# A two-layer encoder step on one core: one head's values, its copies and its operands moved in the first attention

## The chip, the cores and the metric

The kernel runs on one core of a Trainium2 chip. The core has a matrix engine (TensorE, PE in the profile; its weight loads are PEld), a vector engine (DVE), a scalar engine (ACT), GpSimd (POOL) and a queue that issues transfers (SyncE, SP). Each engine works through its own list of instructions in order; semaphores are the only thing that holds one engine for another. The metric is the device time of one execution in microseconds (us), as the median of several.

## The reference, cut to what matters

Two layers over 592 tokens (512 prompt, 64 sample, 16 meta tokens), 1024 channels, all in float32. Layer 0 is an attention with a forget bias, 16 heads of 64 channels; layer 1 is a latent attention. Each layer ends in a squared-ReLU MLP. The change touches layer 0's attention, of which this is the core:

```python
def fox_block(q, k, v, f_q, f_k, mask):
    logits = jnp.einsum('bqhd,bkhd->bhqk', q, k).astype(jnp.float32) * FOX_SCALE
    decay = jnp.transpose(f_q, (0, 2, 1))[..., :, None] - jnp.transpose(f_k, (0, 2, 1))[..., None, :]
    logits = jnp.where(mask, logits + decay, NEG)
    p = jax.nn.softmax(logits, axis=-1).astype(v.dtype)
    return jnp.einsum('bhqk,bkhd->bqhd', p, v)
...
    x = x + o.reshape(bsz, t, FOX_WIDTH) @ w_o_a[l]
x = x + sq_relu_mlp(rmsnorm(x, norm_ffn[l]), w_up[l], w_down[l])
```

The prompt rows attend to themselves and the meta tokens; the 64 sample rows attend to a cache of 256 keys and to themselves. Results have to come out with float32 accuracy, so each operand is split into a high and a low part in a matrix-engine format, and each product is made of two or three products of the parts.

## The kernel before, in words

**Order by hand.** There is no scheduler: each engine's list is written out in its own block, and semaphore counts tie the blocks together. The first attention is a software pipeline over heads, one `fox_step(h)` on each of PE, ACT and DVE. A step h works on three heads at once:

- head h: its scores. The query rows are cut in five tiles, u = 0 to 4 (four of 128 prompt rows, with 144, 272, 400 and 528 keys, and one of 80 sample and meta rows with 336 keys). PE makes the scores (`scores(h, c, u)`), DVE their negated row maximum (`row_max`, L1537, written to `nmx`), ACT the exponential (`exp`, L1071, written to `prob`), DVE the reciprocal of the sum (`recip`, L1543), POOL the scaling (`normalise`, L801).
- head h-1: its probabilities are transposed on PE in six groups (`p_turn`, L2194 and L2187), copied from PSUM by ACT as the high part (`turned`, L1081, `pth`) and subtracted by DVE as the low part (`turned`, L1553, `ptl`). At the end of the step PE starts its product with the values: `weighted_v(h-1, 0, ...)`, the first 256 query rows.
- head h-2: the rest of its product with the values, `rest(h, 1)`, `rest(h, 2)` (the other 256 prompt rows) and `rest(h, 3)` (sample and meta rows), L2238, L2240, L2245 and L2247. When `rest(h, 3)` is done, ACT copies the output to `oh` (L1093) and the correction to `corr`, which is a part of `sq` (L1096), and DVE subtracts (`out`, L1566, shown as `sq<-ps,oh`). `weighted_v(h-1, 0)` writes the same two PSUM banks, so it waits for both copies of head h-2.

"Tile three" in the words of the change is the tile u = 2, with 400 keys. The steps 0 and 1 have no head h-2. Steps 2 to 13 are loops on ACT and DVE; steps 14 and 15 stand behind them with the same order, and step 15 has in addition the first conversion of the output projection's weights (`wo_high(0, 0)` on ACT, L966, behind the exponential of tile 0, and `wo_low(0, 0)` on DVE, L1391).

**PSUM.** Scores use banks 0, 1, 2, 0 and 1, 2 for the tiles 0 to 4, the transposes rotate through banks 3 to 5, the output of a head is in banks 6 and 7.

**Operands by DMA.** The split keys and queries of all heads lie in DRAM (`k_turned`, `q_turned`). `fox_head(h, slot)` on SP loads one head with five DMAs (L609 to L613) into one of three places: `kh`, `kl`, `qh`, `ql` number 0, 1 and 2, taken in the order 1, 0, 2. The third place (number 2: heads 2, 5, 8, 11, 14) lies in the region `R_G`, over the tail of the projection's operand `xgh`. So `fox_head(2)` waits until PE has done the last product of the query projection (`half_used`), and it stands behind the stores of all eight pairs of query heads (L628). Heads 0 and 1 are loaded earlier, after pair 3's stores. From head 3 on, a load waits for the scores of the head three before it (`s_ps`).

**Output projection.** Behind `fox_head(15)` SP issues the eight column blocks of the output weights (`load_wo(0)`, L562, 512 KB each) into the raw weights' region, all counted on one semaphore. The first conversion, on ACT in step 15, waits for all eight.

The rows name lines of the kernel before. Buffer numbers are left out in the trace's rows and shown in the listings of instructions: `prob_53` and `prob_54` are the probabilities of even and odd heads; `kh_65`, `kl_66`, `qh_67`, `ql_68` are the third place, `kh_56` and `kh_55` the key buffers of the two others.

## Time and profile before

| | before |
|---|---|
| median of 3 runs | 1607.72 us (1600.96 to 1609.14) |
| the profiled execution | 1605.67 us, its span 1603.9 us |
| PE busy | 1496.2 us, 93% of the span |
| DVE busy | 1082.1 us, 67% |
| ACT busy | 734.5 us, 46% |
| POOL busy | 423.2 us, 26% |
| mean granted TensorE clock | 0.96 |

The first attention runs from about 195 to 370 us of the span; before it lie the projections, behind it the output projection, an MLP, and the second layer. Most of the 93% of PE is the MLPs, where PE is never without work. In the first attention it is different: between 232 and 370 us PE waits several times in each head's step. The span is the time from the first to the last instruction of the profiled execution; its total time lies 1.8 us above it.

How to read the rows: a row of the timeline starts with its start and its duration in us; brackets at the end give the idle time of the engine before it and the instruction that ended that idle time. The rows stand two sections on.

### The profile page before, as it was taken

What the parts mean: (1) busy time and instruction counts of PE and PEld (TensorE: products, weight loads), DVE (VectorE), ACT (ScalarE), POOL (GpSimd) and SP (SyncE); (2) the same over time, 40 slices, a digit from 0 to 9 for tenths busy, and PEclk for the clock granted to TensorE, in tenths of its full rate; (3) what the DMA queues carried; (4) which work ended last, traced back from release to release, by engine and by line L of the source; (5) the groups of instructions that cost most, each with busy time, mean ns of one, the idle gap of its engine ahead of it and who ended that gap; (6) DMA issues with size and microseconds to landing.
All of it is one profiled execution on the core that took longest, in us unless ns stands there. A gap on an engine that the chain in (4) does not pass through costs nothing.

```text
span 1603.9 us, 29786 instructions
## 1 busy us (share of the span) xinstructions
PE 1496.2 (93%) x10389; PEld 1427.0 (89%) x10389; DVE 1082.1 (67%) x1969; ACT 734.5 (46%) x1510; POOL 423.2 (26%) x430
## 2 busy tenths in 40 slices
PE   8999968879899999999987997999889999999997
PEld 6788967879899999999987786888888999999997
DVE  5223356666988778777673156887598878778775
ACT  5233147664443433433352435888444433434434
POOL 0000057653422213222000003666243212212200
PEclk9999988899999999999998998999899999999998
DMA  8257666451231321322221537220012321331311
GB/s 291 91 151 200 161 167 166 141 134 37 70 106 53 105 100 57 105 76 81 101 83 46 182 126 198 76 70 20 27 53 80 105 96 61 105 105 52 105 53 59
DMA packets 129720, 164.18 MB, mean 102 GB/s; under 512 B 11936, under 2 KB 98912, under 8 KB 129648
## 3 DMA queue, kind: packets, MB, share of 16 engines
q1 hardware_dynamic: 129648, 163.23, 32.8%
q8 instruction: 44, 0.72, 0.2%
q14 instruction: 28, 0.23, 0.0%
HBM read 132.52 MB, written 30.68 MB: 102 GB/s over the span
## 4 chain that ended last, share of the span: by engine, by line
PE 63%; issue 10%; DVE 7%; ACT 6%; DMA 2%; SPq 1%; POOL 0%; ACTq 0%; DVEq 0%; POOLq 0%
PE ps L2373 25%; PE ps L2404 20%; PE ps L1959 9%; PE ps L2125 2%; PE ps L2194 2%; ACT pth L1081 1%; PE ps L2238 1%; ACT prob L1071 1%; PE ps L2240 1%; DVE nmx L1537 1%; SPq L562 1%; DVE ptl L1553 1%; ACT sq L1096 1%; DVE wul L1685 1%; ACT oh L1093 1%
## 5 line engine op out<-in xcount | busy, mean ns | idle before, releaser
L1783 DVE TENSOR_TENSOR xT<-xT,ps 128x592 f32<-128x592 f32 (+1 forms) x256 | 194.9, 762 | 53.7 <-PE ps L2373 52.0
L801 POOL TENSOR_TENSOR prob<-prob,rs 128x144 f32<-128x144 f32 (+4 forms) x160 | 118.6, 753 | 289.5 <-DVE rs L1543 288.9
L2404 PE MATMUL ps<-bh,wuh 128*128 128x296 f32 (+1 forms) x512 | 153.7, 300 | 8.6 <-DVE wul L1685 5.0
L2404 PE MATMUL ps<-bl,wuh 128*128 128x296 f32 (+1 forms) x512 | 153.4, 300 | 0.0
L2404 PE MATMUL ps<-bh,wul 128*128 128x296 f32 (+1 forms) x512 | 153.0, 299 | 0.0
L1553 DVE TENSOR_TENSOR ptl<-ps,pth 128x256 fp32r<-128x256 f32 (+2 forms) x192 | 95.0, 503 | 76.9 <-ACT pth L1081 75.8
L891 POOL TENSOR_TENSOR ssum<-raw 128x512 f32<-128x512 f32 x32 | 50.4, 1574 | 294.8 <-DMA raw<-in_w_up 292.3
L1071 ACT ACTIVATE prob<-ps,nmx 128x144 f32<-128x144 f32 (+4 forms) x160 | 86.2, 539 | 58.2 <-DVE nmx L1537 54.5
L2373 PE MATMUL ps<-hh,dn2h 128*128 128x296 f32 (+1 forms) x512 | 111.0, 298 | 0.0
L2373 PE MATMUL ps<-hl,dn2h 128*128 128x296 f32 (+1 forms) x512 | 110.2, 296 | 0.0
L2373 PE MATMUL ps<-hh,dn2l 128*128 128x296 f32 (+1 forms) x512 | 110.2, 296 | 0.0
L1248 ACT ACTIVATE snap<-ps 128x296 f32<-128x296 f32 (+1 forms) x32 | 13.2, 412 | 208.9 <-PE ps L2404 208.9
L2404 PEld LDWEIGHTS ps<-bh,wuh 128*128 128x128 f32 x512 | 97.0, 189 | 10.3 <-ACT snap L1248 4.5
L2404 PEld LDWEIGHTS ps<-bh,wul 128*128 128x128 f32 x512 | 97.5, 190 | 0.0
L1685 DVE TENSOR_TENSOR wul<-raw,wuh 128x512 fp32r<-128x512 f32 x128 | 97.4, 780 | 0.1
L2404 PEld LDWEIGHTS ps<-bl,wuh 128*128 128x128 f32 x512 | 97.4, 190 | 0.0
L1959 PE MATMUL ps<-wh,xgh 128*128 128x512 f32 (+5 forms) x240 | 91.7, 382 | 4.6 <-DVE zr L1882 3.2
L1236 ACT ACTIVATE hh<-hu 128x592 fp32r<-128x592 f32 (+1 forms) x64 | 44.4, 693 | 107.2 <-DVE hu L1770 107.2
L1959 PE MATMUL ps<-wl,xgh 128*128 128x512 f32 (+5 forms) x240 | 90.3, 376 | 0.0
L1959 PE MATMUL ps<-kh,qh 128*128 128x144 f32 (+5 forms) x192 | 72.4, 380 | 19.2 <-ACT prob L1071 11.9
L1959 PE MATMUL ps<-wh,xgl 128*128 128x512 f32 (+5 forms) x240 | 89.7, 374 | 0.0
L2194 PE MATMUL ps<-cst,prob 128*128 128x128 f32 x448 | 82.1, 299 | 6.1 <-DVE ptl L1553 3.1
(284 smaller groups left out, 4625.0 us busy)
## 6 DMA issues: line engine op xcount, KB each, us to landing
raw<-in_w_up SPq DMA_DIRECT2D x32, 1024.0 KB, 7.2
raw<-in_w_down SPq DMA_DIRECT2D x32, 1024.0 KB, 5.0
raw<-in_w_in_a SPq DMA_DIRECT2D x12, 1024.0 KB, 8.6
kh<-k_turned SPq DMA_DIRECT2D x32, 212.0 KB
k_turned<-kst SPq DMA_DIRECT2D x48, 128.0 KB, 2.5
kv_mla<-stn SPq DMA_DIRECT2D x24, 256.0 KB, 2.0
q_turned<-qst SPq DMA_DIRECT2D x32, 148.0 KB, 2.6
qh<-q_turned SPq DMA_DIRECT2D x16, 296.0 KB
```

The lines of the kernel that those rows point to most:

```text
L801: g.tensor_tensor(prob[c][0:rows, off:off + n], prob[c][0:rows, off:off + n], rs[0:rows, u:u + 1].to_broadcast([rows, n]), ALU.mult).then_ ...
L891: g.tensor_tensor(ssum[:, 1 + 2 * par, :, :], a11, a21, ALU.subtract).then_inc(s_ready, 1)
L1071: s.activation(form(prob[c][0:rows, off:off + n]), src, ACT.Exp, bias=nmx[0:rows, u:u + 1], accum_out=sm[0:rows, u:u + 1]).then_inc(exp_do ...
L1236: s.activation(hh[:, par, m, 0:n], hu[:, m, 0:n], ACT.Square).then_inc(u_sq, 1)
L1553: v.tensor_tensor(dst, src, hi_part.bitcast(F32), ALU.subtract).then_inc(g_lo, 1)
L1685: v.tensor_tensor(up_unit(wul, u), up_source(u, par), up_unit(wuh, u).bitcast(F32), ALU.subtract).then_inc(ul_done, 1)
L1783: v.tensor_tensor(a, a, two_banks(2 + m % 2, n), ALU.add).then_inc(x_ready if last else acc_done, 1)
L1959: return te.matmul(out, a, b, start=start, stop=stop)
L2125: i = te.matmul(ps[:, 2 * q_banks(j) + t, 0:TH], w, x[:, k, TH * t:TH * t + TH], start=(k == 0 and p == 0), stop=(k == KD - 1 and p == 2), ...
L2194: i = te.transpose(ps[:, bank, P * j:P * j + P], prob[1 - c][:, o:o + P], ident)
L2373: i = te.matmul(ps[:, 2 * pair + t, 0:n // 2], w[:, k, c], x[:, k, t * (n // 2):(t + 1) * (n // 2)], start=(k == 0 and p == 0), stop=(k == ...
L2404: i = te.matmul(ps[:, bank, 0:h], w[:, k, :], x, start=(u not in (3, 4, 6) and k == 0 and p == 0), stop=(k == 3 and p == 2), skip_group_ch ...
```

## The change

Four things are changed.

1. On PE, in the steps 2 to 15 of the first attention, `rest(h, 1)` moves ahead of the transposes of group 1, and `rest(h, 2)` and `rest(h, 3)` move ahead of the scores of tile u = 2.
2. On ACT the two copies of `out(h-2)` move from behind the transposed group 2 to ahead of the exponential of tile 2. On DVE the subtraction of `out(h-2)` moves from behind the maximum of tile 3 to ahead of the low part of group 2.
3. The third operand place moves from `R_G` to the end of the raw weights' region. It need not wait for the projection's last product any more, only for the last split of projection weights (`lo_done`), and `fox_head(2)` moves up: behind the stores of pair 5 of the queries, ahead of those of the pairs 6 and 7.
4. The third place now overlaps the last three of the eight blocks of output weights. Blocks 0 to 4 are loaded behind `fox_head(15)` without a wait and have a semaphore of their own; blocks 5 to 7 wait for the scores of head 14. The conversions of blocks 0 to 4 wait for the first five only.

```diff
-        kh.append(at("kh2", [P, KEYS], F32R, R_G))
+        kh.append(at("kh2", [P, KEYS], F32R, R_RAW + 21248))
...
             def load_wo(layer):
-                sp.wait_ge(lo_done, KVD0 if layer == 0 else W_END)
+                if layer == 1:
+                    sp.wait_ge(lo_done, W_END)
                 for m in range(KD):
-                    sp.dma_start(wo_raw(m), wo_src(layer, m)).then_inc(wo_in, 16)
+                    if layer == 0 and m == 5:
+                        sp.wait_ge(s_ps, 5 * (HEADS - 1))
+                    sp.dma_start(wo_raw(m), wo_src(layer, m)).then_inc(wo_in[m // 5], 16)
...
+                if j == 5:
+                    sp.wait_ge(lo_done, KVD0)
+                    fox_head(2, key_slot(2))
...
-            for h in range(2, HEADS):
-                if h == 2:
-                    sp.wait_ge(half_used, KVD0)
-                else:
-                    sp.wait_ge(s_ps, 5 * (h - 2))
+            for h in range(3, HEADS):
+                sp.wait_ge(s_ps, 5 * (h - 2))
...
-                act.wait_ge(wo_in, 128 * (layer + 1))
+                act.wait_ge(wo_in[m // 5], (48 if m // 5 else 80) * (layer + 1))
...
                         exp(h, c, u)
                         if last and u == 0:
                             wo_high(layer, 0)
+                    if not (isinstance(h, int) and h < 2):
+                        out(h - 2, c, pair - 1)
                     exp(h, c, 2)
...
                     turned(h, 2)
-                    if not (isinstance(h, int) and h < 2):
-                        out(h - 2, c, pair - 1)
                     exp(h, c, 3)
...
                     recip(h, 1)
+                    if not (isinstance(h, int) and h < 2):
+                        out(h - 2, c, pair - 1)
                     turned(h, 2)
                     row_max(h, 3)
                     recip(h, 2)
-                    if not (isinstance(h, int) and h < 2):
-                        out(h - 2, c, pair - 1)
...
                     scores(h, c, 0)
+                    if second:
+                        rest(h, 1, pair - 1, 1 - nat, c)
                     p_turn(h, c, 1)
                     scores(h, c, 1)
+                    if second:
+                        rest(h, 2, pair - 1, 1 - nat, c)
+                        rest(h, 3, pair - 1, 1 - nat, c)
                     scores(h, c, 2)
-                    if second:
-                        rest(h, 1, pair - 1, 1 - nat, c)
-                        rest(h, 2, pair - 1, 1 - nat, c)
                     p_turn(h, c, 2)
-                    if second:
-                        rest(h, 3, pair - 1, 1 - nat, c)
```

On ACT, step 14 of the first attention, before: the exponentials of the tiles with 272, 400 and 528 keys, with the high part of group 2 (`pth<-ps 128x4x128`) and the two output copies between them.

```order
L1071 ACTIVATE prob_53,sm<-ps,nmx 128x272
L1071 ACTIVATE prob_53,sm<-ps,nmx 128x400
L1081 ACTIVATE pth<-ps 128x4x128
L1093 ACTIVATE oh<-ps 64x592
L1096 ACTIVATE sq<-ps 64x592
L1071 ACTIVATE prob_53,sm<-ps,nmx 128x528
```

The same place of the changed kernel, whose lines are numbered four higher.

```order
L1075 ACTIVATE prob_53,sm<-ps,nmx 128x272
L1097 ACTIVATE oh<-ps 64x592
L1100 ACTIVATE sq<-ps 64x592
L1075 ACTIVATE prob_53,sm<-ps,nmx 128x400
L1085 ACTIVATE pth<-ps 128x4x128
L1075 ACTIVATE prob_53,sm<-ps,nmx 128x528
```

The copies went from between the high part of group 2 and the exponential of 528 keys to ahead of the exponential of 400 keys; the high part and the exponential of 528 keys are now neighbours.

On DVE, the same step before: low part of group 1, maximum of tile 2, reciprocal, low part of group 2, maximum of tile 3, reciprocal, and then the subtraction of the output.

```order
L1553 TENSOR_TENSOR ptl<-ps,pth 128x3x128
L1537 TENSOR_REDUCE nmx<-ps 128x1
L1543 RECIPROCAL rs<-sm 128x1
L1553 TENSOR_TENSOR ptl<-ps,pth 128x4x128
L1537 TENSOR_REDUCE nmx<-ps 128x1
L1543 RECIPROCAL rs<-sm 128x1
L1566 TENSOR_TENSOR sq<-ps,oh 64x592
L1553 TENSOR_TENSOR ptl<-ps,pth 128x4x128
```

The same place of the changed kernel.

```order
L1557 TENSOR_TENSOR ptl<-ps,pth 128x3x128
L1541 TENSOR_REDUCE nmx<-ps 128x1
L1547 RECIPROCAL rs<-sm 128x1
L1570 TENSOR_TENSOR sq<-ps,oh 64x592
L1557 TENSOR_TENSOR ptl<-ps,pth 128x4x128
L1541 TENSOR_REDUCE nmx<-ps 128x1
L1547 RECIPROCAL rs<-sm 128x1
L1557 TENSOR_TENSOR ptl<-ps,pth 128x4x128
```

The subtraction moved up past the low part of group 2 and the maximum of tile 3. These two are still neighbours, in the same order.

On SP, between the loads of the first values and those of head 3, before.

```order
L620 DMA natv_first_76<-in_cache_v 128x2x128
L628 DMA q_turned<-qst 64x592 x12
L609 DMA kh_65<-k_turned 64x848
L610 DMA kh_65<-k_turned 64x848
L611 DMA qh_67<-q_turned 128x592
L612 DMA kl_66<-k_turned 68x848
L613 DMA ql_68<-q_turned 68x592
L609 DMA kh_56<-k_turned 64x848
```

The same place of the changed kernel.

```order
L624 DMA natv_first_76<-in_cache_v 128x2x128
L632 DMA q_turned<-qst 64x592 x4
L613 DMA kh_65<-k_turned 64x848
L614 DMA kh_65<-k_turned 64x848
L615 DMA qh_67<-q_turned 128x592
L616 DMA kl_66<-k_turned 68x848
L617 DMA ql_68<-q_turned 68x592
L632 DMA q_turned<-qst 64x592 x8
L613 DMA kh_56<-k_turned 64x848
```

Head 2's five loads moved ahead of eight stores of queries (pairs 6 and 7).

## Rows read from the trace of the kernel before

**Rows 1.** The page, section 1, and the groups of lines, PE, with idle time and releasers
```profile
PE 1496.2 (93%) x10389; PEld 1427.0 (89%) x10389; DVE 1082.1 (67%) x1969; ACT 734.5 (46%) x1510; POOL 423.2 (26%) x430
...
L2238 PE MATMUL ps<-pth,vlh 128*128 128x256 f32 (+2 forms) x256 | 68.6, 312 | 15.1 <-DVE sq L1566 14.9 <-POOL vlh L831 0.2
```

**Rows 2.** Timeline of ACT, step 14: start, duration, [idle before, releaser]
```profile
334.99 0.49 ACT L1071 ACTIVATE prob<-ps,nmx 128x272 f32<-128x272 f32 x1
...
336.21 0.59 ACT L1071 ACTIVATE prob<-ps,nmx 128x400 f32<-128x400 f32 x1 [0.64 <-DVE nmx L1537]
...
336.79 0.59 ACT L1081 ACTIVATE pth<-ps 128x512 fp32r<-128x512 f32 x1
337.40 0.66 ACT L1093 ACTIVATE oh<-ps 64x592 fp32r<-64x592 f32 x1
338.09 0.66 ACT L1096 ACTIVATE sq<-ps 64x592 f32<-64x592 f32 x1
338.75 0.70 ACT L1071 ACTIVATE prob<-ps,nmx 128x528 f32<-128x528 f32 x1
```

**Rows 3.** Timeline of DVE in the same step
```profile
335.61 0.56 DVE L1537 TENSOR_REDUCE nmx<-ps 128x1 f32<-128x400 f32 x1
...
337.41 0.69 DVE L1553 TENSOR_TENSOR ptl<-ps,pth 128x512 fp32r<-128x512 f32 x1 [1.17 <-ACT pth L1081]
338.02 0.70 DVE L1537 TENSOR_REDUCE nmx<-ps 128x1 f32<-128x528 f32 x1
...
338.82 0.78 DVE L1566 TENSOR_TENSOR sq<-ps,oh 64x592 f32<-64x592 f32 x1
```

**Rows 4.** Timeline of PE in the same step
```profile
332.08 0.44 PE L2194 MATMUL ps<-cst,prob 128*128 128x128 f32 x2
...
333.36 0.44 PE L1959 MATMUL ps<-kh,qh 128*128 128x400 f32 x1
...
333.93 0.28 PE L2238 MATMUL ps<-pth,vlh 80*128 80x256 f32 x1
...
335.85 0.23 PE L2247 MATMUL ps<-ptl,vlh 80*64 80x80 f32 x1
```

**Rows 5.** Timeline of all engines, where head 2 begins
```profile
209.50 0.46 SPq L609 DMA_DIRECT2D kh<-k_turned  x1
...
216.30 0.41 DVE L1553 TENSOR_TENSOR ptl<-ps,pth 128x240 fp32r<-128x240 f32 x1 [0.88 <-ACT pth L1081]
...
221.08 0.49 PE L1959 MATMUL ps<-kh,qh 128*128 128x144 f32 x1 [5.85 <-DMA ql<-q_turned]
...
222.03 0.31 DVE L1537 TENSOR_REDUCE nmx<-ps 128x1 f32<-128x144 f32 x1 [5.33 <-PE ps L1959]
```

**Rows 6.** Busy time by stretches: PE, PEld, DVE, ACT, POOL, granted clock, DMA share, GB/s
```profile
200.00:205.00 5.00, 3.85 (x29) 3.52 (x27) 1.75 (x7) 1.75 (x6) 0.00 (x0) 1.00 0.82 218
205.00:210.00 5.00, 3.60 (x18) 3.30 (x19) 3.51 (x14) 3.01 (x10) 4.71 (x8) 0.73 0.50 121
...
220.00:225.00 5.00, 3.92 (x17) 3.92 (x18) 2.32 (x8) 1.60 (x6) 2.44 (x5) 0.50 0.49 142
```

**Rows 7.** Timeline of DVE: maximum of tile 0 in steps 3, 12, 13, 15
```profile
233.24 0.30 DVE L1537 TENSOR_REDUCE nmx<-ps 128x1 f32<-128x144 f32 x1
...
314.77 0.31 DVE L1537 TENSOR_REDUCE nmx<-ps 128x1 f32<-128x144 f32 x1
...
325.17 0.30 DVE L1537 TENSOR_REDUCE nmx<-ps 128x1 f32<-128x144 f32 x1
...
342.64 0.29 DVE L1537 TENSOR_REDUCE nmx<-ps 128x1 f32<-128x144 f32 x1
```

**Rows 8.** Timeline of ACT: first conversion of output weights
```profile
345.41 1.06 ACT L966 ACTIVATE wuh<-raw 128x1024 fp32r<-128x1024 f32 x1 [1.97 <-DMA raw<-in_w_o_a]
```

**Rows 9.** Chain of waits: SP issuing the fifth block of output weights
```profile
333.31 1.61 SPq L562
```

**Rows 10.** DMA issues: number, KB each, median us from issue to landing
```profile
raw<-in_w_o_a SPq DMA_DIRECT2D x8, 512.0 KB, 7.1
```

More of the change, by code:

```diff
@@ L109, in build @@
         ql = [at(f"ql{c}", [R_MLA, T], F32R, R_WT + 27584 + 2368 * c) for c in range(2)]
-        kh.append(at("kh2", [P, KEYS], F32R, R_G))
-        kl.append(at("kl2", [P, KEYS], F32R, R_G + 3392))
-        qh.append(at("qh2", [P, T], F32R, R_G + 6784))
-        ql.append(at("ql2", [P, T], F32R, R_G + 9152))
+        kh.append(at("kh2", [P, KEYS], F32R, R_RAW + 21248))
+        kl.append(at("kl2", [P, KEYS], F32R, R_RAW + 24640))
+        qh.append(at("qh2", [P, T], F32R, R_RAW + 28032))
+        ql.append(at("ql2", [P, T], F32R, R_RAW + 30400))
         xgh = at("xgh", [P, KD, T], F32R, R_G)
@@ L245, in build @@
         av_done, o_hi, o_lo, p_zero = sem("av_done"), sem("o_hi"), sem("o_lo"), sem("p_zero")
-        wo_in, wo_hi, wo_lo, wo_ps = (sem(n) for n in ("wo_in", "wo_hi", "wo_lo", "wo_ps"))
+        wo_in = [sem("wo_in0"), sem("wo_in1")]
+        wo_hi, wo_lo, wo_ps = (sem(n) for n in ("wo_hi", "wo_lo", "wo_ps"))
         up_in, dn_in, s_ready = [sem("up_in0"), sem("up_in1")], sem("dn_in"), sem("s_ready")
@@ L1387, in wo_low @@
             def wo_low(layer, m):
-                dve.wait_ge(wo_in, 128 * (layer + 1))
+                dve.wait_ge(wo_in[m // 5], (48 if m // 5 else 80) * (layer + 1))
                 dve.wait_ge(wo_hi, KD * layer + m + 1)
```

## The prediction

> **What bounds the kernel now.** I read the page first. PE is busy 93% of the span, and of its waits one group stands out that the change touches: 15.1 us before `weighted_v`, 14.9 of them ended by DVE's subtraction of an output [rows 1]. That is the first place where a reader would look, and the next views say how little it decides. The timeline of one ordinary step (step 14) shows each engine of the first attention waiting for another. DVE's maxima of tile 0 are 17.47 us apart over the two steps 13 and 14 (325.17 to 342.64), so an ordinary step takes 8.74 us [rows 7]. Follow ACT through it [rows 2]: exponential of tile 1 at 334.99, exponential of tile 2 at 336.21, after an idle 0.64 us for DVE's maximum of tile 2; high part of group 2 at 336.79, the two output copies at 337.40 and 338.09, exponential of tile 3 at 338.75, with no idle time. DVE beside it [rows 3]: low part of group 2 at 337.41, just behind ACT's high part, maximum of tile 3 at 338.02, ready for ACT at about 338.7. So two chains run side by side between 336.79 and 338.75 and both take 1.96 us: on ACT high part, copy, copy; over DVE high part, low part, maximum. The step is a ring through ACT and DVE. PE's wait before `weighted_v` hangs from this ring and does not hold it, because what PE does next is waited for only later.
>
> Two waits stand outside the ordinary step. PE has no operands for head 2: it idles 5.85 us for `ql`, until 221.08. Its loads were issued from 209.50 on, 11.6 us before [rows 5]. And in step 15 ACT idles 1.97 us for the last of eight weight blocks, until 345.41 [rows 8].
>
> **Part 1, head 2 loaded earlier.** The five loads now stand ahead of the stores of pairs 6 and 7, which are issued between about 200 and 207, so they begin some 7 to 9 us earlier. Without its wait, DVE's maximum of tile 0 of head 2 comes right behind the low part that starts at 216.30 and takes 0.41, say 216.71, in place of 222.03: 5.3 us saved [rows 5]. The loads ask for 1.1 MB of time in which the DMA engines have 0.18 and 0.50 of two 5 us stretches free, some 3.4 us, where 1.1 MB at the 218 GB/s of the first stretch takes 5.2 [rows 6]. So the later stores and head 3's loads may be 2 us late: head 3 issued at about 212 and, at the 11.6 us that head 2 took, landed at 223 to 224. It is wanted one step after head 2, at 216.7 + 8.7 = 225.4 or a little later. It fits with 1 to 2 us to spare.
>
> The granted clock is 1.00 at 200 to 205, and 0.50 (1.2 GHz) at 220 to 225, behind PE's idle stretch [rows 6]. Step 2 to 3 takes 233.24 - 222.03 = 11.21 us [rows 5, 7], 2.5 more than an ordinary step. With the idle stretch gone I count these 2.5 us as saved too.
>
> The Trainium skill says (TensorE: Matmul & The Clock Gate, section "HAM oscillation — how this bites in real kernels") that a wait for DMA between groups of matmuls sends the engine back to half its clock, and that the work behind the wait is then paid slow. The trace agrees here, by the 0.50 of rows 6. Without that rule the term would be 5.3 instead of 7.8.
>
> **Part 2, the order of the step.** Removed: ACT's 0.64 us wait, since the copies (336.79 - 334.99 shows the room) now run there. Added: a wait between high part of group 2 and exponential of tile 3. With durations from rows 2 and 3:
> - Tile 1's exponential to tile 2's. Before 336.21 - 334.99 = 1.22. After: the exponential 0.48, copies 338.09 - 337.40 = 0.69 and 338.75 - 338.09 = 0.66, together 1.83.
> - Tile 2's exponential to the high part: 0.58 both times.
> - High part to tile 3's exponential: 1.96 both times. Before, the copies filled it. After, nothing does, because DVE still does low part and maximum in this order: ACT idles 338.75 - 337.40 = 1.35.
> - The rest of the ring, from tile 3's exponential back to the next tile 1's: unchanged, 8.74 - 3.76 = 4.98.
>
> The step grows by 1.83 - 1.22 = 0.61 us, to 9.35. Two things must be in time for that. The copies need `rest(h, 3)`: before, PE starts the step's transposes at 332.08 and ends `rest(h, 3)` at 336.08 [rows 4]; the scores of tile 2 (333.93 - 333.36 = 0.57) and the next transposes now come behind it, so it ends at 335.5 at the latest, nearer 335.2, and tile 1's exponential ends at 335.47: hidden at full clock, with 0.0 to 0.3 to spare. The maximum of tile 2 would follow scores that end near 335.8, and is wanted at 336.8: hidden as well.
>
> There are 14 such steps (2 to 15): 14 x 0.61 = 8.5 us. Against that stand the stretches at half clock. The twelve steps from 3 to 14 take 342.64 - 233.24 = 109.40 us, 4.5 more than 12 x 8.74. Most of this is two steps like that of 314.77 to 325.17, 10.40 us [rows 7], in which PE at half clock is the bound. Their length does not grow with the ring, so the 0.61 is paid 12 times: 7.3 us. Bounds: 0, if ACT's ring does not hold the step after all; and 14 x 1.35 = 18.9, if the new wait comes in full and the 0.64 is not given back. I take 7.3, worked out from the ring.
>
> **Part 3, output weights.** The fifth block is issued at 333.31 and takes until 334.9 [rows 9]; a block lands 7.1 us after its issue in the median [rows 10], so at about 342, before ACT asks at 345.41 - 1.97 = 343.44 [rows 8], which itself comes about 1 us later relative to the loads. Saved: 1.97. Bounds: 0 if the blocks land together, 1.97. The last three blocks are held until head 14's scores, a step ahead of step 15's end; their conversions stand behind those of five blocks and the products of four, and that work hides them. The other semaphore and the moved buffers cost nothing.
>
> **Sum.** -5.3 - 2.5 + 7.3 - 2.0 = -2.5 us. From the profiled execution's 1605.67 that is 1603.2; the median of the runs shown lies 2.05 above that execution, so 1605.2. I say 1605.
>
> **The rivals.**
> - A: PE's wait is the one that counts. The subtraction ends before PE needs the banks, the wait before `weighted_v` (15.1 us over the kernel [rows 1]) is gone from the first attention, and the step does not grow. For it: PE has the largest busy share by far. Against: in rows 2 and 3 the ring closes without PE. With a step unchanged: -9.8, so 1598; with 0.64 per step given back, another 9, 1589.
> - B: PE becomes late. At half clock the 3.1 us from 332.08 to the end of `rest(h, 3)` grow to between 3.7 (by 10.40 over 8.74) and 6.2 (twice), and then the copies and tile 2's exponential wait for PE. With a longer step PE is idle for a greater share, and if that brings half clock to all 14 steps, each takes 10.40 in place of 8.74: +23.2, less 9.8, so +13.4: 1621. It makes the kernel slower from the point where half of the full-clock steps fall. For it: stretches at half clock exist already (the 10.40). Against: the idle time is now split into shorter pieces.
> - C: the loads of head 2 only push those of head 3, whose wait then takes the place of head 2's. 7.8 us come back: +5.3, 1613.
> - D: the change takes nothing from head 2's wait, since the stores ahead of it are late too. The same number as C, and counted with it.
>
> By the Trainium skill (Perfetto Trace Analysis, section "Identifying Performance Opportunities") one takes the most contended engine, finds the gaps on it and makes what ends them come sooner. By that rule A is right, and the sum would be 1598 or less. The trace speaks against it in this stage, since the 1.35 us that ACT idles anew lie on the ring; it is the reason for A's chance.
>
> **How the numbers follow.** A run differs from another by up to 0.5% (1600.96 to 1609.14), so 0.5%, 8 us, is what a measurement can tell from no change. Forecast 0.60, A 0.16, B 0.12, C and D 0.12. The forecast's own range is 1600 to 1611: the terms 2.5, 2.0 and 7.3 may each be off by half. A lies at 1598 and under, B from 1612 to 1621. The range that holds 8 in 10: 1597 to 1614. Faster by over 0.5% (under 1599.7): A and a little of the forecast, 0.18. Slower (over 1615.8): most of B, 0.12. Same: 0.70.
>
> **What would show it.** In the profile after: no PE wait for `ql` at head 2, and a granted clock of 1.00 there; DVE's maxima of tile 0 9.35 us apart; on ACT no idle time before tile 2's exponential and about 1.35 before tile 3's, ended by DVE `nmx`; PE's wait for DVE `sq` gone in the first attention, and PE waiting for `ptl` instead; no wait for the weights in step 15. Wrong would be a step of 8.7 or less (A), or ACT waiting for PE before `oh` in most steps (B), or PE waiting for `ql` at head 3 (C).

## The result and the profile after

The changed kernel takes 1612.72 us (median of 8 runs, 1609.18 to 1613.93), the kernel before, in as many runs, 1605.89 (1600.96 to 1609.14). The ratio is 1.0041, with a 95% interval of 1.0027 to 1.0055. So it is slower by some 7 us, where 2.5 us less was forecast.

The page of the changed kernel, section 1, and four groups of lines of its trace, all over the whole kernel:

```profile
PE 1505.3 (93%) x10389; PEld 1434.5 (89%) x10389; DVE 1084.5 (67%) x1969; ACT 733.8 (46%) x1510; POOL 421.3 (26%) x430
...
L2198 PE MATMUL ps<-cst,prob 128*128 128x128 f32 x448 | 85.5, 309 | 22.1 <-DVE ptl L1557 19.9 <-POOL prob L805 1.9 <-DVE ql L1557 0.2
L2242 PE MATMUL ps<-pth,vlh 128*128 128x256 f32 (+2 forms) x256 | 69.9, 316 | 0.3 <-POOL vlh L835 0.3
L1097 ACT ACTIVATE oh<-ps 64x592 f32 (+1 forms) x32 | 21.2, 661 | 15.1 <-PE ps L2251 14.5
L1541 DVE TENSOR_REDUCE nmx<-ps 128x1 f32<-128x144 f32 (+4 forms) x160 | 79.4, 497 | 19.3 <-PE ps L1963 18.5
```

Three of these groups in the kernel before:

```profile
L2194 PE MATMUL ps<-cst,prob 128*128 128x128 f32 x448 | 82.1, 299 | 6.1 <-DVE ptl L1553 3.1 <-POOL prob L801 1.9 <-DVE ql L1553 0.2
L1093 ACT ACTIVATE oh<-ps 64x592 f32 (+1 forms) x32 | 21.1, 661 | 10.4 <-PE ps L2247 9.7
L1537 DVE TENSOR_REDUCE nmx<-ps 128x1 f32<-128x144 f32 (+4 forms) x160 | 79.2, 496 | 9.8 <-PE ps L1959 8.9
```

PE's wait of 15.1 us before `weighted_v` [rows 1] is gone: 0.3 us are left. Its place is taken by a wait before the transposes, behind DVE's `ptl`: 3.1 us before, 19.9 after. The other engines now wait longer for PE: ACT before the output copy `oh`, ended by the last product of `rest`, 14.5 us in place of 9.7, and DVE before its maxima, ended by the scores, 18.5 in place of 8.9. The work is the same, yet PE is busy 9.1 us longer [rows 1]: the clock.

**Where head 2 and head 3 begin.** The timeline of all engines of the changed kernel (start, duration, idle before and its releaser), which answers to [rows 5]:

```profile
200.08 0.60 SPq L613 DMA_DIRECT2D kh<-k_turned  x1
...
212.26 0.46 SPq L613 DMA_DIRECT2D kh<-k_turned  x1
...
213.59 0.44 PE L2198 MATMUL ps<-cst,prob 128*128 128x128 f32 x2 [1.08 <-DVE ptl L1557]
...
224.40 0.49 PE L1963 MATMUL ps<-kh,qh 128*128 128x144 f32 x1 [0.60 <-DMA ql<-q_turned]
...
225.35 0.31 DVE L1541 TENSOR_REDUCE nmx<-ps 128x1 f32<-128x144 f32 x1 [0.27 <-PE ps L1963]
```

Head 2's loads are issued 9.4 us earlier than before and its wait is gone. Head 3's are issued at 212.26 and PE waits only 0.60 us for them.

Stretches of the changed kernel (PE, PEld, DVE, ACT and POOL busy, granted clock, DMA share, GB/s), against [rows 6]:

```profile
220.00:225.00 5.00, 2.34 (x15) 1.69 (x15) 2.84 (x8) 2.60 (x8) 3.24 (x5) 0.83 0.60 150
225.00:230.00 5.00, 5.00 (x27) 5.00 (x26) 1.74 (x7) 1.87 (x6) 1.17 (x2) 0.50 0.80 195
225.00:350.00 125.00, 102.75 (x683) 94.75 (x683) 75.13 (x208) 78.14 (x219) 75.25 (x103) 0.81 0.58 154
```

The half clock (1.2 GHz) that stood behind head 2's wait is still there, one step later: PE is busy 2.34 of 5 us at 220 to 225 and then runs at 0.50. The same 125 us of the kernel before, for comparison with the last row:

```profile
225.00:350.00 125.00, 105.28 (x759) 96.80 (x758) 80.89 (x223) 87.26 (x240) 81.22 (x112) 0.89 0.59 159
```

In equal time the changed kernel runs 76 products fewer, at a mean granted clock of 0.81 in place of 0.89. Added up in pieces of 1 us from 200 to 380 us of the span, time at half clock is 44 us before and 61 us after.

**An ordinary step at full clock** is what the prediction said. ACT in step 13, against [rows 2]:

```profile
331.82 0.66 ACT L1097 ACTIVATE oh<-ps 64x592 f32 x1
...
333.19 0.59 ACT L1075 ACTIVATE prob<-ps,nmx 128x400 f32<-128x400 f32 x1
...
333.77 0.59 ACT L1085 ACTIVATE pth<-ps 128x512 fp32r<-128x512 f32 x1
...
335.74 0.70 ACT L1075 ACTIVATE prob<-ps,nmx 128x528 f32<-128x528 f32 x1 [1.37 <-DVE nmx L1541]
```

The 0.64 us before tile 2's exponential is gone, 1.37 us stands before tile 3's. DVE beside it, against [rows 3] and [rows 7]:

```profile
330.14 0.30 DVE L1541 TENSOR_REDUCE nmx<-ps 128x1 f32<-128x144 f32 x1
...
334.40 0.69 DVE L1557 TENSOR_TENSOR ptl<-ps,pth 128x512 fp32r<-128x512 f32 x1 [1.00 <-ACT pth L1085]
335.00 0.70 DVE L1541 TENSOR_REDUCE nmx<-ps 128x1 f32<-128x528 f32 x1
...
339.62 0.30 DVE L1541 TENSOR_REDUCE nmx<-ps 128x1 f32<-128x144 f32 x1
```

Low part and maximum still stand one behind the other between ACT's high part and its exponential. The step is 339.62 - 330.14 = 9.48 us; most full-clock steps are 9.44.

**A step with half clock in it** is not. ACT in step 7:

```profile
271.06 0.66 ACT L1097 ACTIVATE oh<-ps 64x592 f32 x1 [1.02 <-PE ps L2251]
...
272.60 0.59 ACT L1075 ACTIVATE prob<-ps,nmx 128x400 f32<-128x400 f32 x1 [0.20 <-DVE nmx L1541]
```

DVE, whose maximum of tile 2 that exponential waits for:

```profile
272.00 0.57 DVE L1541 TENSOR_REDUCE nmx<-ps 128x1 f32<-128x400 f32 x1 [2.05 <-PE ps L1963]
```

and PE in the same step, against [rows 4]:

```profile
265.46 0.69 PE L2198 MATMUL ps<-cst,prob 128*128 128x128 f32 x2 [1.54 <-DVE ptl L1557]
...
270.62 0.31 PE L2251 MATMUL ps<-ptl,vlh 80*64 80x80 f32 x1
270.73 0.68 PE L1963 MATMUL ps<-kh,qh 128*128 128x400 f32 x1
```

From the step's first transposes to the end of `rest(h, 3)` PE takes 270.93 - 265.46 = 5.5 us, where 3.1 were reckoned at full clock, and ACT waits 1.02 us for it. The scores of tile 2 come only then, so behind its two copies ACT waits another 0.20 us for DVE's maximum of tile 2, for which DVE has waited 2.05 us. This step is 11.93 us long. The two waits of ACT stand in each of the five long steps between head 3 and head 15 (0.70 to 1.03 us and about 0.2). PE was late in long steps of the kernel before too, but at another place: ACT waited for the transposes of group 2, here in step 8:

```profile
281.97 0.60 ACT L1081 ACTIVATE pth<-ps 128x512 fp32r<-128x512 f32 x1 [1.35 <-PE ps L2194]
```

Step 15: ACT's first weight conversion comes with no wait, against [rows 8].

```profile
349.66 1.04 ACT L970 ACTIVATE wuh<-raw 128x1024 fp32r<-128x1024 f32 x1
```

**The account**, from DVE's maxima of tile 0 in both profiled executions (us):

| | before | after | difference |
|---|---|---|---|
| head 1 begins | 207.41 | 206.26 | -1.15 (ahead of all changed code) |
| head 1 to 2 | 14.62 | 9.16 | -5.46 |
| 2 to 3 | 11.21 | 9.93 | -1.28 |
| 3 to 15 (12 steps) | 109.40 | 123.61 | +14.21 |
| 15 to the first block of the MLP | 111.8 | 110.2 | -1.6 |

The last row ends at the first group of 96 down products in the chain of waits. Before:

```profile
454.44 13.13 PE ps L2373 x96
```

after:

```profile
459.13 13.13 PE ps L2377 x96
```

which is +4.7. The rest of the span's +7.1 (1603.9 to 1611.0), some 2.4 us, lies behind it in code that did not change. No run explains it, and it is less than executions of one kernel differ by (before: 1600.96 to 1609.14).

### The profile page after: what moved, and what is told of

Read it like the earlier page. It is cut to its first block, busy times and chain, and to the rows that moved or that the text cites. A ratio compares the mean times of both kernels' runs of the same rounds, so it can differ in the third digit from the quotient of the medians.

```text
span 1611.0 us, 29786 instructions
## 1 busy us (share of the span) xinstructions
PE 1505.3 (93%) x10389; PEld 1434.5 (89%) x10389; DVE 1084.5 (67%) x1969; ACT 733.8 (46%) x1510; POOL 421.3 (26%) x430
## 4 chain that ended last, share of the span: by engine, by line
PE 61%; issue 10%; DVE 8%; ACT 7%; SPq 2%; DMA 2%; ACTq 0%; POOL 0%; DVEq 0%; POOLq 0%
PE ps L2377 25%; PE ps L2408 20%; PE ps L1963 9%; ACT prob L1075 2%; ACT pth L1085 2%; DVE nmx L1541 2%; PE ps L2242 1%; PE ps L2198 1%; PE ps L2244 1%; DVE ptl L1557 1%; PE ps L2129 1%; SPq L632 1%; DVE wul L1395 1%; DVE wul L1689 1%; ACT oh L1097 1%
## 5 line engine op out<-in xcount | busy, mean ns | idle before, releaser
L2377 PE MATMUL ps<-hh,dn2l 128*128 128x296 f32 (+1 forms) x512 | 110.2, 296 | 0.0
L2377 PE MATMUL ps<-hl,dn2h 128*128 128x296 f32 (+1 forms) x512 | 110.2, 296 | 0.0
L1252 ACT ACTIVATE snap<-ps 128x296 f32<-128x296 f32 (+1 forms) x32 | 13.2, 412 | 210.4 <-PE ps L2408 210.4
L2198 PE MATMUL ps<-cst,prob 128*128 128x128 f32 x448 | 85.5, 309 | 22.1 <-DVE ptl L1557 19.9
L1541 DVE TENSOR_REDUCE nmx<-ps 128x1 f32<-128x144 f32 (+4 forms) x160 | 79.4, 497 | 19.3 <-PE ps L1963 18.5
```

The costliest lines, as they stand in the source:

```text
L1541: v.tensor_reduce(nmx[0:rows, u:u + 1], logits(u)[0], AX.XY if u == NT - 1 else AX.X, ALU.max, negate=True).then_inc(max_done, 1)
L2198: i = te.transpose(ps[:, bank, P * j:P * j + P], prob[1 - c][:, o:o + P], ident)
L2377: i = te.matmul(ps[:, 2 * pair + t, 0:n // 2], w[:, k, c], x[:, k, t * (n // 2):(t + 1) * (n // 2)], start=(k == 0 and p == 0), stop=(k == ...
```

## The experiments

All in one table first. "Step" is the commonest distance between DVE's maxima of tile 0, in us; "half" is the time at half clock between 200 and 380 us of the span; the ratio is against the kernel before on the same chip. "Operands alone" is the change without its new order of instructions.

| run | median us | ratio, 95% | step | half |
|---|---|---|---|---|
| before | 1605.9 | 1 | 8.74-8.94 | 44 |
| after | 1612.72 | 1.0041 (1.0027-1.0055) | 9.44 | 61 |
| e1 operands alone | 1599.72 | 0.9965 (0.9949-0.9981) | 8.74 | 48 |
| e2 order alone | 1620.74 | 1.0090 (1.0062-1.0118) | 9.66 | 61 |
| e3 after, max 3 early | 1592.07 | 0.9910 (0.9885-0.9935) | 8.05-8.19 | 31 |
| e4 after, 4 products | 1604.83 | 0.9989 (0.9976-1.0003) | 9.43 | 24 |
| e5 PE's order alone | 1612.48 | 1.0035 (1.0024-1.0046) | 10.0-10.4 | 63 |
| e6 copies alone | 1638.35 | 1.0197 (1.0180-1.0215) | 11.3-13.2 | 85 |
| e7 operands, max 4 early | 1592.10 | 0.9913 (0.9886-0.9940) | 7.67-7.77 | 27 |
| e8 operands, 4 products | 1595.77 | 0.9926 (0.9903-0.9950) | 8.74-8.92 | 24 |
| e9 PE's order, 4 products | 1610.62 | 1.0034 (1.0022-1.0045) | 10.07-10.41 | 27 |
| e10 after, 2 products | 1611.47 | 1.0036 (1.0022-1.0049) | 9.44-11.57 | 58 |
| e11 e7 with 2 products | 1587.56 | 0.9906 (0.9869-0.9943) | 7.84-7.87 | 27 |
| e12 steps rewoven | 1589.67 | 0.9886 (0.9855-0.9916) | 7.03-8.98 | 24 |
| e13 PE's order, max 4 early | 1611.96 | 1.0047 (1.0027-1.0067) | 10.18-10.31 | 68 |
| e14 PE's order, `rest(h, 1)` only | 1600.64 | 0.9970 (0.9957-0.9982) | 8.73 | 48 |

**e1 and e2, the two halves.** e1 keeps the new places and loads and takes the order of all three engines back; e2 is the kernel before with the new order.

```diff
 # e1, against after (PE); ACT's and DVE's out() go back likewise
-                    if second:
-                        rest(h, 1, pair - 1, 1 - nat, c)
                     p_turn(h, c, 1)
                     scores(h, c, 1)
-                    if second:
-                        rest(h, 2, pair - 1, 1 - nat, c)
-                        rest(h, 3, pair - 1, 1 - nat, c)
                     scores(h, c, 2)
+                    if second:
+                        rest(h, 1, pair - 1, 1 - nat, c)
+                        rest(h, 2, pair - 1, 1 - nat, c)
                     p_turn(h, c, 2)
+                    if second:
+                        rest(h, 3, pair - 1, 1 - nat, c)
```

> The third operand place, the early load of head 2 and the split load of the output weights as in the changed kernel; PE, ACT and DVE in the order of the kernel before. My sum: -5.3 (wait for head 2) -2.5 (half clock behind it) -2.0 (wait for weights) = -9.8 us, so about 1596 beside 1605.9, with the ordinary step at 8.74 us and the stretches at half clock as before (3 to 7 us long, together some 26 us from step 3 on). Rival: these parts are worth less, since the wait only moves to head 3, and then the time is 1602 or more.

> The new order on PE, ACT and DVE alone; operands and weights loaded as before. If the operand parts are worth -9.8, the order must cost 6.8 + 9.8 = +16.6 us: about 1622. Of it 14 x 0.70 = 9.8 is the longer full-clock step (9.44 against 8.74), the rest stretches at half clock that are 6.5 to 10 us long in place of 3 to 7. Rival: parts and order interact (the early load of head 2 disturbs later loads), and then the order alone costs under +10: below 1616.

The order costs 13.0 us over e1 and 14.9 over before; the operands alone are worth 5.9, where 9.8 were expected. The two parts do not quite add up: -5.9 + 14.9 = +9.0, and together they cost 6.8. With head 2's wait still there, the new order makes heads 1 to 3 longer as well: 28.15 us in e2's trace, 25.83 before. If all 14 steps were at full clock, 14 x 0.70 = 9.8 us would be the ring's; the rest comes at half clock. The half clock did not leave e1: step 3 still takes 10.70 us, so the 2.5 us counted for it did not come back.

**e3, the ring through ACT and DVE, its size.** If DVE's low part and maximum hold ACT, exchanging them must shorten the step by about the 1.37 us of the wait.

```diff
 # DVE, against after
+                    row_max(h, 3)
                     turned(h, 2)
-                    row_max(h, 3)
                     recip(h, 2)
```

> The changed kernel with DVE's maximum of tile 3 ahead of the low part of group 2, in place of behind it. If the ring through ACT and DVE sets the full-clock step (high part, low part, maximum, exponential of tile 3), ACT's new wait of 1.35 us before tile 3's exponential goes and the full-clock step falls from 9.44 to about 8.0. PE is then busier, and the stretches at half clock should shrink. Together at least 10 us faster than the changed kernel: 1602 or less. Rival: PE's late remaining values set the step, and the swap changes it by under 0.2 us: 1610 to 1613.

ACT's timeline in e3:

```profile
284.46 0.59 ACT L1085 ACTIVATE pth<-ps 128x512 fp32r<-128x512 f32 x1
...
284.94 0.70 ACT L1075 ACTIVATE prob<-ps,nmx 128x528 f32<-128x528 f32 x1
```

No wait is left, the step is 8.05 to 8.19 us, and 20.6 us are gained by one exchange. From head 3 to head 15 e3 takes 102.18 us in place of 123.61; of these 21.4 us some 12 x 1.3 = 16 are the ring's, and the rest goes with the half clock, 31 us in place of 61. The ring is shown for steps at full clock.

**e4 and e8, the clock.** Four products of a mask and the identity, 128x512 each, whose result nobody reads, stand at the head of each step from head 2 on. In e4 they fill PE's wait there; in e8 that wait is a little earlier, before `weighted_v`, and they come behind it.

```diff
 # PE, against after (e4) and against e1 (e8); range(2) in e10 and e11
                     second = not (isinstance(h, int) and h < 2)
+                    if second:
+                        pe.wait_ge(exp_done, h * 5 - 1)
+                        for _ in range(4):
+                            te.matmul(ps[:, 0, :], idr[:], mask[:, 0:512], start=True, stop=True, skip_group_check=True)
                     p_turn(h, c, 0)
```

> The changed kernel with four more matrix products of 128x512 into bank 0 on PE ahead of the first transposes of steps 2 to 15, where PE idles about 1.2 us (work whose result is written over). They take some 0.9 us at full clock and fit in the idle time. If the half clock follows from PE's idle share, the long stretches at half clock shrink or go and the kernel is 5 to 10 us faster than the changed one: 1603 to 1608. Rival: the half clock comes whatever PE does in its waits; then the products cost 0.85 us more in each of the half-clock steps and the kernel is up to 10 us slower: 1613 to 1623.

> The order of before, operands as in the changed kernel, and the four extra matrix products of 128x512 on PE ahead of the first transposes of steps 2 to 15. There PE has no idle time in this order (it idles 1.27 us one group earlier, ahead of the values of head h-1), so the 0.9 us push the first transposes and scores back. If PE's place in the ring has the slack that the timeline shows (DVE takes tile 0's maximum 1.1 us after the scores end), the full-clock step stays within 0.1 us of 8.74, and fewer stretches at half clock give some 3 to 6 us back: 1594 to 1597. Rival: the products displace PE's work and the time is 1600 to 1608.

A stretch of e4, against the 0.81 of after:

```profile
225.00:350.00 125.00, 107.76 (x773) 90.19 (x772) 80.00 (x220) 83.94 (x234) 78.39 (x107) 0.97 0.59 156
```

Work that computes nothing makes the kernel 7.9 us faster (1612.72 to 1604.83), and e8 3.9 us faster than e1. With little half clock left and equally much in both (24 us), the order costs 9.1 us (e4 over e8): about the 14 x 0.70 = 9.8 of the full-clock step. So of the 13.0 us, 9 are the ring's and 4 the clock's, if two differences of medians, each uncertain by some 2 us, are trusted so far.

**e5 and e6, the order split.** e5 puts `out` of ACT and DVE back and keeps PE's new order; e6 does the opposite.

> The changed kernel with ACT's copies and DVE's subtraction put back behind the high part of group 2 and the maximum of tile 3; PE keeps the new order. If the ring through ACT and DVE makes the loss, the full-clock step is back at 8.7 to 8.9 us and the kernel within 4 us of the run with the operands alone (1599.7): 1600 to 1604. Rival: PE's order itself is what costs (tile 2's scores come 1.5 us later), and most of the 13 us between the changed kernel and the run with the operands alone stay: 1608 or more.

> The changed kernel with PE put back in the order of before; ACT's copies and DVE's subtraction stay early. The copies then wait for the last of the remaining values, which PE ends 0.6 to 0.9 us after tile 1's exponential, so the full-clock step grows from 9.44 to about 10.1 and the kernel to 1620 or so. Rival: the place of the copies costs nothing by itself, and the time is that of the run with the operands alone, 1600.

Both were expected too fast. In e6 PE is the one that is late, by ACT's timeline:

```profile
281.06 0.66 ACT L1097 ACTIVATE oh<-ps 64x592 f32 x1 [3.61 <-PE ps L2251]
```

so moving the copies without PE's products costs 38.6 us over e1. e5 is the surprise: by the ring through ACT and DVE it should have been as fast as e1, and it is as slow as the whole change. PE's timeline in e5:

```profile
244.72 0.35 PE L2242 MATMUL ps<-pth,vlh 80*128 80x256 f32 x1 [1.26 <-DVE sq L1570]
...
249.86 0.43 PE L1963 MATMUL ps<-kh,qh 128*128 128x400 f32 x1
...
253.18 0.43 PE L2191 MATMUL ps<-cst,prob 80*128 80x80 f32 x3 [0.53 <-DVE ptl L1557]
254.87 0.35 PE L2242 MATMUL ps<-pth,vlh 80*128 80x256 f32 x1 [1.27 <-DVE sq L1570]
```

and DVE's:

```profile
250.61 0.57 DVE L1541 TENSOR_REDUCE nmx<-ps 128x1 f32<-128x400 f32 x1 [0.67 <-PE ps L1963]
...
253.83 0.78 DVE L1570 TENSOR_TENSOR sq<-ps,oh 64x592 f32<-64x592 f32 x1
```

Here is a second ring, with PE in it. `weighted_v` waits for DVE's subtraction; then come transposes 0, scores 0, `rest` 1, transposes and scores 1, `rest` 2 and 3, and only then the scores of tile 2, at 249.86. DVE's maximum of tile 2 waits for them (0.67), ACT's exponential for that, and high part, low part, maximum of tile 3 and subtraction follow to the next `weighted_v`. It takes 254.87 - 244.72 = 10.15 us, longer than the 8.74 of the other ring. Before, `rest` stood behind the scores of tile 2 and outside this ring. The clock plays into it, by e5's stretches:

```profile
245.00:249.00 4.00, 4.00 (x23) 3.81 (x22) 2.33 (x9) 2.16 (x8) 2.99 (x3) 0.57 0.82 202
249.00:255.00 6.00, 4.20 (x36) 3.71 (x35) 3.74 (x9) 4.31 (x12) 1.92 (x3) 1.00 0.40 119
```

PE falls to half clock right behind the two waits at the end of each step, and runs the part of the ring that is its own slowly.

**e9, e7, e13, e14: is it the second ring?** e9 puts the four products of e4 into e5, at the same place. PE's wait is ahead of `weighted_v` in this order, so they come behind it and don't fill it.

> The run with PE's new order alone (1612.5; ACT and DVE as before), with the four extra matrix products of 128x512 ahead of the first transposes. In its trace the full-clock step is 8.73 to 8.82 as in the old order, but a stretch at half clock falls in each step and makes it 10.0 to 10.4. If PE's idle time brings the half clock, the products keep the clock up, the steps fall to 8.8 to 9.1 and the time to 1596 to 1600. Rival: PE's late scores make the steps long by themselves, whatever the clock; then the products make PE later still: 1612 to 1625.

Half clock fell from 63 to 27 us and the time stayed (1610.62 against 1612.48), which neither the forecast nor its rival had. The reason is in PE's timeline of e9:

```profile
252.88 0.36 PE L2242 MATMUL ps<-pth,vlh 80*128 80x256 f32 x1 [1.26 <-DVE sq L1570]
253.60 1.10 PE L2274 MATMUL ps<-mask,idr 128*128 128x512 f32 x4
254.54 0.38 PE L2198 MATMUL ps<-cst,prob 128*128 128x128 f32 x2
...
262.36 0.49 PE L2242 MATMUL ps<-pth,vlh 80*128 80x256 f32 x1 [1.27 <-DVE sq L1570]
...
273.37 0.35 PE L2242 MATMUL ps<-pth,vlh 80*128 80x256 f32 x1 [1.27 <-DVE sq L1570]
```

with the clock of the first of these two rounds, by e9's stretches:

```profile
250.00:260.00 10.00, 8.22 (x65) 7.29 (x63) 6.43 (x18) 7.00 (x20) 6.21 (x9) 1.00 0.67 162
```

The four products stand inside the second ring: 262.36 - 252.88 = 9.48 us, of which they take 254.54 - 253.60 = 0.94. Without them it would be 8.54, just under the first ring's 8.74; with half clock in it e5's is 10.15, so 1.6 us of each of its steps are the clock's. In e9 only every second round has half clock in it, and that one takes 273.37 - 262.36 = 11.01 us. The mean of the two is 10.25, as long as e5's: what the products save at half clock they take themselves. This was worked out after the run, so e13 and e14 put it to the test. First e7, which is e1 with DVE's maximum of tile 4 ahead of the low parts, and shortens the ring through ACT and DVE:

```diff
 # DVE, against e1 (e7) and against e5 (e13)
+                    row_max(h, 4)
                     turned(h, 3)
                     turned(h, 4)
-                    row_max(h, 4)
                     recip(h, 3)
```

> The order of before, operands as in the changed kernel, and DVE's maximum of tile 4 ahead of the low parts of the groups 3 and 4. In the timeline of before ACT idles 1.20 us ahead of tile 4's exponential, for low parts and maximum in this order. If the step is this ring, it falls from 8.74 by 1.0 to 1.2 us to about 7.6, close to PE's own work of 7.0, and the half clock comes less often since PE idles less: 1599.7 - 14 x 1.1 = 1584 or less. Rival: PE's wait for the subtraction of the output sets the step, and nothing changes: 1600.

The step of 7.6 us that was expected is there (7.67 to 7.77), but only in five of the twelve steps from head 3 to head 15, and the time is 8 us above the 1584 expected. DVE waits for PE (timeline of DVE in e7):

```profile
259.17 0.31 DVE L1541 TENSOR_REDUCE nmx<-ps 128x1 f32<-128x144 f32 x1 [1.25 <-PE ps L1963]
266.94 0.31 DVE L1541 TENSOR_REDUCE nmx<-ps 128x1 f32<-128x144 f32 x1 [0.19 <-PE ps L1963]
```

The same exchange in e5 must gain nothing if the second ring holds it, and about 15 us if the first does:

> PE in the new order, copies and subtraction as before, and DVE's maximum of tile 4 early. Theory of a ring through PE: subtraction of the output (DVE), values of head h-1, transposes, scores and remaining values up to tile 2's scores (PE), maximum (DVE), exponential, high part (ACT), low part, maximum, subtraction (DVE): by the rows of before 0.78 + 0.25 + 0.97 + 3.63 + 0.60 + 0.58 + 2.03 = 8.8 us at full clock, and 4.5 us of it PE work that half clock stretches. It does not pass through the maximum of tile 4, so the step stays at 8.8 or more and the time at 1606 to 1613. Rival, the ring through ACT and DVE alone: the step falls to about 7.7 as in the old PE order, and the time to 1592 to 1598.

It gained nothing (1611.96 against 1612.48), and DVE waits for the scores of tile 2 as in e5, in e13's timeline:

```profile
289.17 0.57 DVE L1541 TENSOR_REDUCE nmx<-ps 128x1 f32<-128x400 f32 x1 [0.66 <-PE ps L1963]
```

One round of the ring is at full clock from end to end in e13, by PE's timeline:

```profile
233.33 0.35 PE L2242 MATMUL ps<-pth,vlh 80*128 80x256 f32 x1 [0.31 <-DVE sq L1570]
...
242.26 0.36 PE L2242 MATMUL ps<-pth,vlh 80*128 80x256 f32 x1 [1.26 <-DVE sq L1570]
```

It takes 242.26 - 233.33 = 8.93 us at a granted clock of 1.00 (233 to 242 us), where the first ring is down to 7.67, so here the second ring holds the step at full clock as well.

And e14 keeps of PE's new order only the move of `rest(h, 1)`:

```diff
 # PE, against e5
                     scores(h, c, 1)
+                    scores(h, c, 2)
                     if second:
                         rest(h, 2, pair - 1, 1 - nat, c)
+                    p_turn(h, c, 2)
+                    if second:
                         rest(h, 3, pair - 1, 1 - nat, c)
-                    scores(h, c, 2)
-                    p_turn(h, c, 2)
```

> Only the first remaining part moved on PE (rest 1 ahead of the transposes of group 1); rest 2 and 3 behind tile 2's scores as before; copies and subtraction as before. The ring through PE loses the 1.15 us of rest 2 and 3 and falls to 7.7, below the 8.74 of the ring through ACT and DVE: time within 4 us of the operands alone (1599.7). Rival: PE's pieces of idle time, not the ring, bring the half clock and the loss; then moving one part changes the clock too and part of the loss stays: 1605 to 1612.

With `rest` 2 and 3 (1.1 us at full clock) behind the scores of tile 2, the step is 8.73 again and the time e1's. The timeline of DVE in e14:

```profile
290.43 0.31 DVE L1541 TENSOR_REDUCE nmx<-ps 128x1 f32<-128x144 f32 x1
299.16 0.30 DVE L1541 TENSOR_REDUCE nmx<-ps 128x1 f32<-128x144 f32 x1
```

The second ring is shown: 11.8 us (e5 over e14) hang on the place of two short groups of products.

In the changed kernel the subtraction is early and `weighted_v` no longer waits for it, so the ring is entered elsewhere: PE's transposes wait for DVE's `ptl` (1.54 us at 265.46). The same work of PE, up to the scores of tile 2, then stands in it, and in step 7 ACT's exponential waits for what comes of them. That this sets the long steps of the changed kernel is read from its trace; e13 and e14 test PE's order without the early copies.

**e10, e11, e12.** e10 halves the products of e4: no gain worth the name (1611.47), half clock 58 us. The gain does not grow in proportion. e11 adds two to e7, and e12 reweaves the steps of all three engines so that high parts come ahead of exponentials and maxima ahead of low parts.

> The changed kernel with two extra products in place of four (four: 1604.8, half clock 24 us in the first attention, against 61 without). If the gain follows PE's busy share, two give about half of it: 1607 to 1610, with 30 to 50 us of half clock. Rival: the clock answers to something else that four products changed by chance, and two give all or nothing: 1605 or 1612.

> The run with DVE's maximum of tile 4 early (1592.1; full-clock step 7.67) and two extra products on PE. PE has 7.0 us of work in 7.67, so 0.45 more just fits. If the remaining 27 us of half clock come from idle time they shrink and 2 to 5 us are gained: 1587 to 1590. Rival: PE is the bound in this order and 14 x 0.45 less the rest of the slack is lost: 1593 to 1598.

> Operands as in the changed kernel, and all three engines' first-attention steps rewoven by the same chains: each maximum ahead of the low part beside it, exponentials and copies alternating with high parts on ACT, the remaining values 1 and 2 between the scores of tiles 1 and 2 on PE, and tile 4's scores behind the last transposes. By the durations of the trace the full-clock step is then 7.2 to 7.4 us, near PE's own 7.0. PE hardly idles and the half clock is rare: 1592 - 14 x 0.4 = 1586, less a few us of half clock: 1583 to 1588. Rival: PE is already the bound in the order with the early maximum, and the time stays 1592.

e11 evens the steps (most are 7.84 to 7.87); its median is 4.5 us under e7's, which the intervals don't tell apart, and its half clock is the same, so if there is a gain it is not for the reason expected. e12 has steps of 7.03 and others of 8.98 and gives no more (1583 to 1588 were expected). e3, e7, e11 and e12 beat the kernel before by 14 to 18 us and the changed one by 21 to 25, and their intervals overlap.

## Why the prediction failed

- **Head 2** was right: 5.3 us forecast, 5.46 measured, head 3's loads issued at 212.26. PE waits 0.60 us for them, where 1 to 2 us to spare were reckoned, but a wait of 0.60 is no rival C.
- **The half clock behind it**, "with the idle stretch gone I count these 2.5 us as saved too", was wrong. Step 2 to 3 gave 1.3, and steps 3 to 4 took 12.53 us in its place; even e1, with nothing but the wait gone, keeps a step of 10.70 there. The cause named was not the only one.
- **The ring and its size** were right as far as they went: 9.35 forecast, 9.44 measured; ACT waits 1.37 for 1.35, and e3 gets it back by the exchange the ring points to.
- **The failed step** is the one behind it: "Their length does not grow with the ring, so the 0.61 is paid 12 times: 7.3 us". Those twelve steps cost 14.2. 8.4 are 12 x 0.70; the other 5.8 are steps with half clock, which grew from 10.40 to between 10.53 and 12.53, because the copies and tile 2's maximum now wait for PE at half clock, and which came more often (5 of the 12 steps in place of 2; 61 us of half clock for 44). Rival B described this and had a chance of 0.12; the time, 1612.7, lies just inside its 1612 to 1621, with 5 steps of 12 and not all of them.
- **"In rows 2 and 3 the ring closes without PE"** is true of the full-clock step that these rows show and was carried over unexamined to the new order. There PE closes a second ring, through the scores of tile 2 behind `rest` 2 and 3. The working of Part 2 asked only whether those scores come in time at full clock, and they do, by a little; at half clock they don't. PE's order alone, with the operands, takes as long as the whole change (e5, 1612.48).
- **Rival A**, that PE's wait counts, is refuted: that wait is gone and the kernel is slower. By the Trainium skill (Perfetto Trace Analysis, section "Identifying Performance Opportunities") the most contended engine's gaps are what to close. The runs here differ: the order that closed PE's 15 us gap cost 13.0 us (after over e1), while e3, which changes only DVE's order against after, gained 20.6.
- **The weights** were right: 2.0 forecast, 1.6 measured, no wait left.

The sum, with what was measured: -5.5 - 1.3 + 14.2 - 1.6 = +5.8 us, for -2.5 forecast. Head 2, the ring at full clock and the weights came out by the mechanism that was named for each, not by luck. The forecast of "faster" hung on the 2.5 us of half clock alone, since -5.3 + 7.3 - 2.0 = 0, and on the half clock behind them staying as it was; no row showed either.

## What to carry to other kernels

Where engines in fixed order wait for each other every step, write down every ring that closes, each engine's new order included, and the time round it at both clocks; the longest sets the step, and neither busy shares nor the biggest wait tell which it is. Room of a few tenths of a microsecond at full clock is no room if PE spends a quarter of the stage at half clock, as here before the change (44 of 180 us). The cheap gains lie where two instructions of one engine stand in a ring and only the second is waited for: exchanging them gained 20.6 us over the changed kernel (e3) and 7.6 over e1 (e7).

## What was not expected of the hardware

Extra products made the kernel faster: four of 128x512 (0.94 us) per step raised the mean granted clock of this stage from 0.81 to 0.97 and gave 7.9 us; two left it at 0.82 and gave nothing that can be told from no change. Half clock came with no long wait of PE: in e5 it falls in every step behind waits of 0.53 and 1.27 us, in a stage where PE is busy 84% of the time (104.66 of 125 us). What exactly decides it stays open.
